# Feed-forward of a decoder step, split into two phases: all gate/up steps first with gated tiles kept in DRAM, then the down projection in four parts

### Which function is being tuned?

```python
def conv_ffn(h, prev, w_gate, w_up, cw, cb, w_down):
    g = h @ w_gate
    ext = jnp.concatenate([prev, g], axis=1)
    a = jax.nn.silu(causal_dwconv(ext, cw, cb)) * (h @ w_up)
    return a @ w_down, ext[:, ext.shape[1] - (FFN_CONV_W - 1):]
```

### What does the change do?

1. All 22 gate/up steps (`STEPS_GU`) run in one stretch, and all down pairs behind them.
2. The 38 gated tiles of the first 19 steps go to DRAM (`GATED`): SP stores two tiles a step (`spill_gated`), DVE does not make their sums, and before it writes the next two tiles it waits for the store (`s_ast`). The last three steps (`KEPT`) keep their six tiles in SBUF with sums as before.
3. The down projection has four parts, `PARTS`: 6, 14, 10 and 14 tiles, so m = 3, 7, 5, 7, with eight pairs each: 32 down pairs where there were 48. The number of matmuls is the same (8 x 7 x 22).
4. At the start of parts 0, 1 and 2 SP starts one DMA that reads the next part's tiles back (into the place of the normed activations or of `region_c`).
5. The three sums of a part that was read back are made on POOL, four `tensor_tensor` over m x 272 columns each, as soon as the tiles have landed, so while the part before is being multiplied.
6. Output rows, the new state and the squares lie in other places; the state's two stores have a semaphore of their own, for which ACT and DVE wait one round later.

```diff
-FFN_CHUNKS = [8, 8, 8, 8, 6, 6]
+STEPS_GU = FT // 2
+KEPT = 3
+PARTS = [(FT - 2 * KEPT, 2 * KEPT), (0, 14), (14, 10), (24, 14)]
...
+        GATED = nc.dram_tensor("gated_spill", (P, FT * TOK), F32, kind="Internal").ap()
...
+        part_tiles, part_sums = [AT], [ATS]
+        for c, (_, n) in enumerate(PARTS):
+            if c:
+                home, at, to = (RB, RF, 0) if c % 2 else (RC, RC, n * TOK)
+                part_tiles.append(flat(home, 0, n, TOK))
+                part_sums.append([flat(at, to + n // 2 * HALF * s, n // 2, HALF) for s in range(3)])
...
+            def spill_gated(i):
+                sp.wait_ge(s_ar, i * 3 + 3)
+                sp.dma_start(GATED[:, ds(i * (2 * TOK), 2 * TOK)], AT[:, 0:2, :].rearrange("p a t -> p (a t)")).then_inc(s_ast, 16)
+
+            load_gate_up(0)
+            with sp.Fori(1, STEPS_GU - KEPT) as i:
+                load_gate_up(i)
+                spill_gated(i - 1)
...
+            for c, (f0, n, gd) in enumerate(down_plan):
...
+                load_down(0, n, gd, rows)
+                if c + 1 < len(PARTS):
+                    g0, m, _ = down_plan[c + 1]
+                    if c == 0:
+                        sp.wait_ge(s_ast, X_DONE + 16 * (STEPS_GU - KEPT))
+                    sp.wait_ge(s_prod, PRODUCTS * gd)
+                    sp.dma_start(part_tiles[c + 1].rearrange("p a t -> p (a t)"), GATED[:, g0 * TOK:(g0 + m) * TOK]).then_inc(s_ald[c], 16)
+                with sp.Fori(1, 4) as i:
+                    load_down(i, n, gd, rows)
...
+                if kept:
+                    dve.wait_ge(s_ast, X_DONE + 16 * (STEPS_GU - KEPT))
+                elif type(i) is not int:
+                    dve.wait_ge(s_ast, i * 16 + X_DONE)
...
+            for c in range(1, len(PARTS)):
+                at = part_tiles[c].rearrange("p (m j) t -> p j m t", j=2)
+                b11, b12, b21, b22 = [at[:, j, :, h * HALF:(h + 1) * HALF] for j in range(2) for h in range(2)]
+                t1, t2, t4 = part_sums[c]
+                pool.wait_ge(s_ald[c - 1], X_DONE + 16)
+                pool.tensor_tensor(t1, b12, b11, ALU.subtract).then_inc(s_ats, 1)
+                pool.wait_ge(s_ats, 4 * c - 3)
+                pool.tensor_tensor(t2, b22, t1, ALU.subtract).then_inc(s_ats, 1)
+                pool.tensor_tensor(b12, b22, b12, ALU.subtract).then_inc(s_ats, 1)
+                pool.wait_ge(s_ats, 4 * c - 2)
+                pool.tensor_tensor(t4, b21, t2, ALU.subtract).then_inc(s_ats, 1)
             turned(pool, end_of("ffs"))
-            store(O[9][0, 0], FSR[0:2, :])
-            store(O[19][0].rearrange("b t c -> (b t) c"), FSR[2:18, :])
+            store(O[9][0, 0], FSR[0:2, :], s_fss)
+            store(O[19][0].rearrange("b t c -> (b t) c"), FSR[2:18, :], s_fss)
```

More of the change, by code:

```diff
@@ L2180, in _ @@
             half_root(0)
[L2182 to L2222, removed]
@@ new lines, in _ @@
+            gd = down_plan[-1][2]
+            for i in range(4):
+                first_product(0, gd + 2 * i, 0)
+                for t in range(4 * i - 4, 4 * i) if i else ():
+                    final_square(t)
+                    act.wait_ge(s_fsq, t + 1)
+                    act.activation(XT[:, t, :], XT[:, t, :], ACT.Copy, scale=VEC[:, t, 4:5]).then_inc(s_fg, 1)
+                first_product(0, gd + 2 * i + 1, 1)
+                for t in (KT - 4, KT - 3) if i == 3 else ():
+                    final_square(t)
+                first, end, job = late_turned(i)
+                if i == 1:
+                    act.wait_ge(s_fss, MST_DONE + 32)
+                for k in range(first, end):
+                    turned_tile(k, job)
@@ L3107, in _ @@
[L3107 to L3114 removed]
+                    dve.tensor_tensor(a1[:, lo], a1[:, lo], FC[1][:, lo], ALU.mult).then_inc(s_ar, 1)
@@ new lines, in gate_up @@
+                dve.tensor_tensor(t4, a1[:, lo], t2, ALU.subtract).then_inc(s_at, 1)
+            gate_up(0)
+            with dve.Fori(1, STEPS_GU - KEPT) as i:
+                gate_up(i)
+            with dve.Fori(0, KEPT) as i:
+                gate_up(i, STEPS_GU - KEPT, kept=True)
+            for c, (f0, n, gd) in enumerate(down_plan[:-1]):
+                with dve.Fori(0, 4) as i:
+                    loop = Chain(dve, s_fl, i * 8 + (DOWN_TICKS + 32 * c))
+                    for k in range(2):
+                        weight_sums(i, gd + k, k, n // 2, WS)
+                        residual_pair(i, gd + k, k, loop)
@@ new lines, in _ @@
+            f0, n, gd = down_plan[-1]
+            for i in range(4):
+                loop = Chain(dve, s_fl, FFN_TICKS - 32 + 8 * i)
+                for k in range(2):
+                    weight_sums(0, gd + 2 * i + k, k, n // 2, WS)
+                    residual_pair(0, gd + 2 * i + k, k, loop, 2 * i)
+                first, end, job = late_turned(i)
+                if i == 1:
+                    dve.wait_ge(s_fss, MST_DONE + 32)
+                for k in range(first, end):
+                    turned_tile(k, job)
```

272 lines of the change are left out of this document (152 added, 120 removed).

### Where does the old version spend its time?

The page is one execution under the profiler, slowest core; times in us unless marked ns, Lnnn a source line. Parts: engine busy times, 40 slices in busy tenths (PEclk is TensorE's granted clock), DMA queues, the critical chain, the costliest instruction groups (busy, mean ns, idle before and its releaser), DMA issues.

```text
span 3170.0 us, 41013 instructions
## 1 busy us (share of the span) xinstructions
PE 3084.1 (97%) x14482; PEld 2489.4 (79%) x14482; DVE 1694.1 (53%) x3450; ACT 371.7 (12%) x905; POOL 92.0 (3%) x144
## 2 busy tenths in 40 slices
PE   8999999999889999999999999999999999999998
PEld 7888887788546885777888888888888888888876
DVE  7899351354656335446445455544554454555556
ACT  3000121110542002120000000000000000000013
POOL 0000000100021000000000000000000000000001
PEclk9999999999999999999999999999999999999999
DMA  7222234340238224622213222322232223213212
GB/s 235 67 66 80 70 94 125 97 133 21 80 105 285 80 66 156 230 96 84 89 53 103 83 85 60 106 80 79 60 100 90 75 64 102 81 56 114 80 49 93
DMA packets 298290, 306.95 MB, mean 97 GB/s; under 512 B 12680, under 2 KB 280588, under 8 KB 296255
## 3 DMA queue, kind: packets, MB, share of 16 engines
q1 hardware_dynamic: 292410, 279.35, 28.0%
q0 software_dynamic: 5760, 26.03, 2.5%
HBM read 291.37 MB, written 23.14 MB: 99 GB/s over the span
## 4 chain that ended last, share of the span: by engine, by line
PE 78%; DVE 2%; ACT 2%; issue 0%; DMA 0%; DVEq 0%; SPq 0%; ACTq 0%
PE ps L973 60%; PE ps L1328 6%; PE ps L944 2%; PE ps L1720 2%; PE ps L1565 2%; PE ps L1219 2%; PE ps L1367 1%; ACT xT_region_b L2008 1%; PE ps L1466 1%; PE ps L1355 0%; PE ps L1356 0%; PE ps L1297 0%; ACT xT_region_b L1822 0%; PE ps L1411 0%; PE ps L1744 0%
## 5 line engine op out<-in xcount | busy, mean ns | idle before, releaser
L973 PE MATMUL ps<-xT_region_b,weight_ring 128*128 128x272 f32 x2080 | 492.6, 393 | 1.1 <-DVE weight_ring L2275 1.1
L973 PEld LDWEIGHTS ps<-xT_region_b,weight_ring 128*128 128x128 f32 x2080 | 396.2, 191 | 83.5 <-issue 1.5
L973 PE MATMUL ps<-region_c,weight_ring 128*128 128x272 f32 x1664 | 401.2, 392 | 0.0
L973 PEld LDWEIGHTS ps<-region_c,weight_ring 128*128 128x128 f32 x1664 | 315.7, 190 | 65.2 <-issue 0.5
L973 PE MATMUL ps<-region_f 128*128 128x272 f32 x1408 | 336.9, 392 | 0.0
L973 PEld LDWEIGHTS ps<-region_f 128*128 128x128 f32 x1408 | 267.5, 190 | 55.1
L949 PE MATMUL ps<-xT_region_b,weight_ring 128*128 128x272 f32 x1216 | 279.9, 393 | 1.6 <-ACT region_f L1822 1.0
L949 PEld LDWEIGHTS ps<-xT_region_b,weight_ring 128*128 128x128 f32 x1216 | 230.6, 190 | 49.5 <-issue 2.2
L1834 ACT ACTIVATE ext<-ps 128x272 f32<-128x272 f32 x100 | 39.7, 397 | 1622.9 <-PE ps L973 1609.3
L973 PE MATMUL ps<-region_f,weight_ring 128*128 128x272 f32 x960 | 229.8, 392 | 0.0
L973 PEld LDWEIGHTS ps<-region_f,weight_ring 128*128 128x128 f32 x960 | 182.3, 190 | 37.5
(11 more groups left out here) (418 smaller groups left out, 3635.4 us busy)
## 6 DMA issues: line engine op xcount, KB each, us to landing
weight_ring<-in_w_ffn_gate SPq DMA_DIRECT2D x44, 1024.0 KB, 4.9
weight_ring<-in_w_ffn_up SPq DMA_DIRECT2D x44, 1024.0 KB, 5.0
weight_ring<-in_w_in SPq DMA_DIRECT2D x36, 1024.0 KB, 5.3
weight_ring<-in_w_ffn_down SPq DMA_DIRECT2D x64, 512.0 KB, 4.1
weight_ring<-in_w_out SPq DMA_DIRECT2D x16, 1024.0 KB, 5.3
weight_ring<-in_w_ffn_down SPq DMA_DIRECT2D x32, 384.0 KB, 3.6
region_f<-in_cache_k_cmp SPq DMA_DIRECT2D x64, 128.0 KB, 2.0
region_f<-in_cache_v_cmp SPq DMA_DIRECT2D x64, 128.0 KB, 2.0
```

What stands on the lines that cost most here:

```text
L973: mm = pe.matmul(prod(k, r), lhs[:, t, :], rhs[:, t, :], start=(t == 0), stop=(t == m - 1))
```

### How fast was the old version?

| | |
|---|---|
| median of 3 runs | 3170.76 us (3170.42 to 3171.15) |
| profiled execution, first to last instruction | 3170.0 us |
| PE busy | 3084.1 us (97%), mean granted clock 0.992 |
| PEld busy | 2489.4 us (79%) |
| DVE busy | 1694.1 us (53%) |
| ACT / POOL busy | 371.7 us / 92.0 us |
| DMA | 306.95 MB, mean 97 GB/s |

### Faster or slower?

New time over old: 1.0080, so slower.

The changed kernel takes 3196.76 us (median of 4 runs, 3195.86 to 3200.87) against 3170.95 us for the kernel before (3170.42 to 3172.36, 4 runs): 1.0080 of it, 95% interval 1.0066 to 1.0095. It is 25.8 us slower, where +26.8 us was forecast. The profiled execution is the slowest of the four, with a span of 3199.2 us; 5.5 us of that lie ahead of the feed-forward block, whose first product starts at 1440.8 us instead of 1435.3. So what follows is read inside the block.

The account below looks back on a forecast made before the run. PE's own matmuls were taken to bound the block. 11.8 + 0 + 12.7 + 3.5 - 1.2 = +26.8 us gave a span of 3196.8 us, 3197.6 us with the median's 0.8 us; range 3178 to 3211 us.

Parts of the forecast that it names:

- What bounds the kernel: Feed-forward block: PE's own matmuls bound it from 1435.26 to 3074.60 us; a smoother order can win some 1.6 us.
- The gain that the order itself can give: Feed-forward block: fewer chunk boundaries and 32 down pairs instead of 48 were to give -1.2 us.
- The stores: Gate/up steps: SP's DMA of gated tiles to DRAM, 544 KB a step, holds nothing behind it: 0 us.
- The read-back: Starts of parts 0, 1, 2: tiles land 13, 11 and 13 us in, with the third pair's weights taken as costing 0.
- rival 3: Read-back holds the third pair's weights, 6 us late in part 0: 3200 to 3204 us; 0.06, shared with clearly longer POOL instructions.
- POOL's instruction: Part sums on POOL: one subtraction takes 4.6 us for 1904 columns and 3.3 us for 1360.
- Stall of part 0: Part 0, pair 2: PE waits 11.8 us for the second sum of weights, delayed behind POOL's four instructions.
- Part 1: Down part with m = 7: both sums of weights end before PE wants them, no stall.
- Part 2: Down part with m = 5, pair 1: second sum of weights behind POOL's fourth instruction, stall 12.7 us.
- Clock: After the two long stalls PE resumes at its lower clock, 1.7 us lost each: 3.5 us.
- several turns between POOL instructions: Rival: DVE catches up in bursts between POOL instructions, about half the stalls: +12 to +15, 3183 to 3186 us; chance 0.17.
- DVE always first: Rival: POOL starts only where DVE idles: 3173.6 us; chance 0.14 with all ways of losing nothing.

Follow-up runs that it names:

- e1: Changed kernel with POOL's twelve subtractions working on one column instead of 1904 or 1360: 3171.25 us, ratio 0.9997 to the kernel before.
- e3: Changed kernel with each of POOL's four long instructions waiting for the third product of a further pair: 3172.20 us, ratio 1.0001 to the kernel before.
- e4: Changed kernel with each POOL subtraction cut into two pieces (4 + 3 tiles or 3 + 2): 3186.62 us, ratio 1.0048 to the kernel before.
- e8: Changed kernel run again unedited, on the chip of the experiments: 3198.08 us, ratio 1.0086 to the kernel before.
- e5: Changed kernel without part sums: four POOL memsets of 4116 columns in part 0, one-column work in parts 1 and 2: 3172.50 us, ratio 1.0003.
- e6: Changed kernel with only the first of POOL's four instructions held to a later pair's third product, the others following freely: 3194.02 us, ratio 1.0067.

### Why was the prediction right, point by point?

- *What bounds the kernel* held: with POOL's sums out of the way the same order takes 3171.25 us (e1) and 3172.20 us (e3), the time of before. The gain that the order itself can give was put at 1.2 us. In the profiled execution what is left over for it is 1.0 us. In e3 the block is 2.2 us shorter than before, of which 1.7 us is that its first 32 records ran at the full clock (7.57 us against 9.22 in the earlier trace rows); that leaves 0.5. So the term was 0.2 to 0.7 us too large. Either figure is far less than the scatter of the runs (3169.21 to 3178.13 us for the kernel before), so it is what two traces leave over and not a gain that the times show.
- *The stores* at 0 us: right, no wait on PE. That a store of 544 KB takes an eighth of 17.5 us, 2.2 us, was wrong: it took 6.3 us, but nothing stood in its way. *The read-back* was put at 13, 11 and 13 us into the parts. It came later: POOL's first instructions start 14.2, 13.3 and 15.1 us after the issues at 2572.5, 2662.8 and 2842.9 us, which is 14.8, 13.9 and 15.7 us into the parts. That is near the slower pace of the two given, and weights did not come late for it: PE has no wait for `weight_ring` from a DMA, so rival 3 falls.
- *POOL's instruction* at 4.6 and 3.3 us: measured 4.22 and 3.06 us, 2.2 ns a column. Here the row of before misled: 1343 ns for 544 columns, scaled by columns with a fixed share of 0.1 us, was too much. Both times fit (4220 - 1343) / (1904 - 544) = 2.12 ns a column and about 0.19 us for any length, and the 190 ns that e1's one-column instructions took show that share directly. The Trainium skill ("GPSIMD Engine Reference", section "Performance versus the Vector engine") has 4497 ns for 2048 columns, which gives an estimate of 4.2 us for 1904; the trace agrees, with 4.22 us.
- *Stall of part 0*: 11.8 forecast, 10.6 measured. The mechanism and the place (s2 of pair 2) are as written, with one of the steps different: L2314 was already through, and the four turns went to L2318, L2322, L2326 and s1. A later start and shorter instructions offset each other. *Part 1*: none forecast, 0.2 us measured; the 1.5 us to spare of the forecast were used up, since POOL started 3 us later. *Part 2*: 12.7 forecast, 9.2 measured. The read-back landed later, so that L2322 (now L2371) was through as well and s2 went behind the third instruction, not the fourth. One turn fewer took 4.9 us off the term and the shorter instructions 1.2 us; the later start put 2.7 us back.
- *Clock*: 3.5 forecast, 4.7 measured. The row of before came from a pause of 1.1 us, and such a pause does not always cost it. The same pause stands ahead of the block in every trace, and in e1, e3, e4 and e8 the clock stayed at 1.00 behind it. In e3 (chain of waits: start us, us, what ran):

```profile
1436.86 7.57 PE ps L1010 x32
```

These are the 32 records that took 9.22 us in the earlier trace rows. The first 16 of them took 3.9 us in those four traces and 5.4 to 5.6 us in the other six, those of the kernel before and of the changed kernel above among them. So "after a standstill PE resumes at the lower clock" is more than that row shows; it held for the two long stalls, behind which PE worked 3.1 and 5.8 us at 0.50.

- *Rivals*: several turns between POOL instructions, and DVE always first, are excluded by the rows of part 0, four additions in a row, one behind each instruction, by the two sums of part 2, 0.04 us apart and each held for a whole instruction, and by e4. The rule of the Trainium skill ("SBUF — State Buffer", section "SBUF: two separate sides"), that the two engines hold the shared ports as a lock for a whole instruction, agrees: DVE waited for the end of a 4.2 us instruction as of one of 1.3 us. The same section of the Trainium skill says that a DVE operation with two SBUF inputs meets this lock only against a GpSimd operation that reads SBUF; e5 agrees, with 0.44 and 0.56 us beside four memsets.

The mechanism is as forecast, shown by e1 to e4. The sum, 26.8 us, came out within 1 us of the 25.8 measured. That closeness is luck: the waits were put 4.5 us too high (24.5 against 20.0), the clock 1.2 too low and the order's gain 0.2 too high, which leaves 23.7 us for the block, and 2 us of the measured difference are not in the block.

### What carries over to other kernels?

- Before moving elementwise work to GpSimd, count the VectorE instructions with both inputs in SBUF that stand between its start and the next thing the busy engine needs: each costs up to one whole GpSimd instruction, as long as GpSimd has instructions left. The total of GpSimd's work says little; here 49 us of it (140.8 us busy against 92.0) cost some 26 us of time or nothing, by how it was cut and placed.
- Cut such work into pieces of the size of VectorE's own operations, or let each long instruction wait for a point at which VectorE has just delivered. One `wait_ge` ahead of each of them, on a counter that already existed, took the loss away (e3). One ahead of only the first of four left 22 us of it (e6, 3194.02 - 3172.03).
- Where a trace shows the bounding engine's steps at one constant pace across every boundary, a new order has nothing to win; look for what it adds.

### What did the runs show of the hardware beyond that?

- VectorE and GpSimd took strict turns in the two stalls: after each GpSimd instruction one waiting DVE addition with both inputs in SBUF ran, even between two GpSimd instructions with no wait between them (2595.25 us follows 2591.00 + 4.30), and the next one waited again. GpSimd's instruction of 4.2 us, the longer one, set the pace.
- A DVE addition that waited ended a little sooner behind GpSimd's instruction than its own length: 0.3 us behind for 272 columns (0.44 us alone), 0.4 us for 384 (0.56) and 0.7 us for 640 (0.81).
- GpSimd's `tensor_tensor` costs about 0.19 us plus 2.12 ns a column (190 ns for 1, 1343 for 544, 3.06 us for 1360, 4.22 us for 1904), and a `memset` of 4116 columns 3.57 us (14.29 us for four, gaps included).
- Around a 10.6 us pause of TensorE the granted clock was 0.50 (1.2 GHz) for 10.2 us, around one of 5.8 us (e6, part 2) for 6.7 us. After a pause of 1.1 us it was 0.50 in some executions and 1.00 in others.
